# Half of a modulation map moved to dot products on VectorE, and matmuls split at 512 columns

## The chip, the cores and the metric

The kernel runs on one core of one Trainium2 chip. The metric is the device time of one execution in microseconds (us). Three runs of the kernel before took 2802.61, 2808.68 and 2809.1 us, with a median of 2808.68.

## The reference

One step of a four-layer backbone over 512 latent tokens and 128 context tokens, 1024 wide, in float32. The layers' mixers are attention, pooling, a 2-D Fourier transform and attention; each is followed by a gated ConvFFN. Before both parts of a layer the tokens are normalised and modulated, and the result is added through a gate. Cut to what this case touches:

```
def ada_mods(cond, w, b):                      # cond: c for latents, c_ctx for context
    mod = (jax.nn.silu(cond) @ w + b)[:, None, :]       # w: 1024 x 6144 per layer
    return jnp.split(mod, 6, axis=-1)          # shift, scale, gate of both parts

sh1, sc1, g1, sh2, sc2, g2 = ada_mods(cond, ada_w[i], ada_b[i])
x = x + g1 * mixer(modulate(rmsnorm(x, norm_mix[i]), sh1, sc1))
x = x + g2 * conv_ffn(modulate(rmsnorm(x, norm_ffn[i]), sh2, sc2), ...)

def conv_ffn(h, w_in, conv_w, conv_b, w_out):  # w_in 1024 x 5632, w_out 2816 x 1024
    u = h @ w_in                               # then a width-3 convolution over tokens
    gate, val = jnp.split(u, 2, axis=-1)
    return (jax.nn.silu(gate) * val) @ w_out
```

## The kernel before

Tokens lie along the free dimension, 642 columns: latents from column 1 to 512, context from 514 to 641, and two spare columns (0 and 513) that carry the modulation's shift as if it were a token. Channels lie on the 128 partitions, so x and h are eight tiles of 128 channels.

**Units.** The weight matrices are cut into units: 128 output channels with their 8 row groups of 128 (`KT`), or 11 (`HALF`) in the second FFN matrix. SyncE loads a unit into `w_raw` (line 357), two buffers in turn. ScalarE makes its high half `w_hi` (L896, fp32r, a type that TensorE takes in one pass), VectorE the low half `w_lo` (L1200), and TensorE multiplies. `products` issues five matmuls per row group: the high weights with 386 high columns of h (L515), with 386 low columns (L516), with the last 256 columns of both halves side by side (L517, 512 wide), then the low weights with 386 (L518) and 256 columns (L519). The 386 go to one PSUM bank, the rest to the next. Seven units take a `plain` form of six matmuls (L511, L512, three times 386 and 256), whose tail needs no adding: the last of w_o in the two attention layers, the last of w_fnet, and the last of w_out in each layer.

**After a unit.** ScalarE copies the tail's low part out of PSUM (`tail_copy`, L901), VectorE adds it (`add_tails`, L1334) and scales (`rescale`, L1341 and L1343), or for a unit that updates x multiplies by the gate and adds (`update`, L1363).

**An FFN half.** Each layer's FFN is done in two halves. A half has 22 up units, gate and value channels in turn (a pair), and 8 down units of 11 row groups. In `up_step` VectorE rescales unit u, makes `w_lo` of unit u + 2, then adds two taps of the convolution (L1566, L1568) to what ScalarE started (`conv_out`, L1144). After the second unit of a pair it also makes the product of the gate (SiLU on ScalarE, L1150) and the value, and its two halves `f` (L1574 to L1581). The down units read `f`; the first waits for each row group of it (`fl_made`).

**The modulation map.** The columns of `ada_w` come in 24 chunks of 256 a layer (1 MB each, SyncE line 368). `ada_multiply` (L629) multiplies a chunk in plain float32: eight matmuls of 256 columns, four of them beside each other in 32-column strips. Layer 0's chunks run at the start and in its attention; in each FFN half of layers 0 to 2, twelve chunks of the next layer do, one behind the second up unit and one behind every further pair, two at the end of the up units. Then the rows are copied out and turned (`ada_copy`, `ada_turn`), and `ada_add` writes them with the bias into `mods`. `gain` reads them when the next layer begins.

The order on each engine is the order in which the code is written; semaphores do the rest. SyncE issues all transfers in one queue.

Of the kernel before, what the change touches and what calls it, by code (L numbers as in the profile page):

```python
# [27 lines left out]
P = 128  # L28
# [3 lines left out]
LAT0, CTX0 = 1, 514  # L32
NT = 642
TAIL = 256
MAIN = NT - TAIL
# [22 lines left out]
FIRST_PAIRS = FIRST_CHUNKS // 2  # L58
COND_COLS = 62
ROW_COLS = 32  # L60
SHIFT_AT = (0, CTX0 - 1)
SHIFTS = slice(0, CTX0, CTX0 - 1)
# [30 lines left out]
def build(nc, t):  # L93
    with ExitStack() as ctx:
# [14 lines left out]
        ada_rows = sb("ada_rows", [P, AW])  # L109
        cond_act = sb("cond_act", [P, KT, COND_COLS])  # L110
# [49 lines left out]
        with ExitStack() as a:  # L160
# [6 lines left out]
            band = sb("band", [P, 512], F32, a)  # L167
# [71 lines left out]
        cond_in = sem("cond_in")  # L239
        ada_mm = sem("ada_mm")  # L240
# [90 lines left out]
        KEYS = ((128, 384), (0, 384), (0, 384), (0, 256), (128, 256))  # L331
        BLOCKS = ((1, 2, 3), (0, 1, 2, 3), (0, 1, 2, 3), (0, 1, 3), (1,))
        WORK = [(nb, tile) for nb in range(5) for tile in range(KT)]

# [17 lines left out]
        def _(sp):  # L352
# [16 lines left out]

            def chunk_rows(c):  # L370
                return t["ada_w"][c].rearrange("p (k c) -> p k c", k=KT)
# [17 lines left out]
            sp.dma_start(conv[:], t["conv"]).then_inc(conv_in, 16)  # L389
            sp.wait_ge(ada_mm, FIRST_CHUNKS)  # L390

            for layer, kind in enumerate(KINDS):
# [30 lines left out]
                for half in range(2):  # L423
# [6 lines left out]
                    c0 = NCH * (layer + 1) + half * NCH // 2  # L430

                    with sp.Fori(0, HALF // 2) as i:
                        for n in range(4):
                            load_unit(i * 4 + (ub + n), n % 2, KT, looped(t["w_in"], KT, i * 4 + (up_row + n)))
                            if n % 2 and layer + 1 < DEPTH:
                                if kind == "pool":
                                    sp.wait_ge(pool_done, KT)
                                c = i * 2 + (c0 + n // 2)
                                load_chunk(c, n // 2, looped(t["ada_w"], KT, c))
                    load_units(ub + 2 * HALF - 2, 2)  # L440
                    if layer + 1 < DEPTH:
                        for c in range(c0 + HALF - 1, c0 + HALF + 1):
                            load_chunk(c, c % 2, chunk_rows(c))

                    with sp.Fori(0, KT // 2) as i:
                        for n in range(2):
                            load_unit(i * 2 + (ub + 2 * HALF + n), n, HALF,
                                      looped(t["w_out"], HALF, i * 2 + ((2 * layer + half) * KT + n)))
                    if half and layer + 1 < DEPTH and KINDS[layer + 1] == "pool":

                        sp.wait_ge(ada_mm, NCH * (layer + 2))
                        sp.dma_start(ada_w[0][:], t["w_pool"]).then_inc(w_pool_in, 16)
# [8 lines left out]
        def _(pool):  # L461
# [6 lines left out]
            pool.sem_inc(fl_made, 1)  # L468
            for s in range(2):
                pool.memset(u_pad[s][:], 0.0).then_inc(setup_done, 1)  # L470
            pool.memset(rstd[:], 1.0).then_inc(setup_done, 1)

            for layer in range(DEPTH):
                for second in (False, True):
# [6 lines left out]
                    if KINDS[layer] == "attn" and not second:  # L481
# [6 lines left out]
                        for w in range(w0, w0 + 40):  # L488
                            nb, tile = WORK[w - w0]
                            end = KEYS[nb][1] if nb == 4 else 512  # L490
# [3 lines left out]
                            if nb == 4:  # L494
                                pool.wait_ge(t_done, 2 * (w - 2))
# [7 lines left out]
        def _(pe):  # L503
            def products(par, kk, b, first, last, plain=False):
# [3 lines left out]
                wh, wl = w_hi[par][:, kk, :], w_lo[par][:, kk, :]  # L508
                if plain:
                    for n, (w, part) in enumerate(((wh, 0), (wh, 1), (wl, 0))):  # L510
                        pe.matmul(main, w, b[:, part, 0:MAIN], start=(first and n == 0), stop=(last and n == 2))  # L511
                        mm = pe.matmul(wide[:, 0:TAIL], w, b[:, part, MAIN:NT], start=(first and n == 0),  # L512
                                       stop=(last and n == 2))
                    return mm
                pe.matmul(main, wh, b[:, 0, 0:MAIN], start=first, stop=False)  # L515
                pe.matmul(main, wh, b[:, 1, 0:MAIN], start=False, stop=False)  # L516
                pe.matmul(wide, wh, b[:, :, MAIN:NT], start=first, stop=last, skip_group_check=True)  # L517
                pe.matmul(main, wl, b[:, 0, 0:MAIN], start=False, stop=last)  # L518
                return pe.matmul(wide[:, 0:TAIL], wl, b[:, 0, MAIN:NT], start=False, stop=last,  # L519
                                 skip_group_check=True)  # L520
# [140 lines left out]
            for layer, kind in enumerate(KINDS):  # L661
# [4 lines left out]
                if kind == "attn":  # L666
# [22 lines left out]
                    def scores(w):  # L689
# [7 lines left out]
                        for hd in range(2):  # L697
# [4 lines left out]
                            first = TOKEN_BLOCKS[nb] + lo - P  # L702
                            mm = pe.matmul(out[:, lo:hi], q, qkv[rows, K0 + ga, first:first + hi - lo],  # L703
                                           start=True, stop=True)
                            if nb < 4:
                                mm = pe.matmul(out[:, 384:512], q, ck[rows, ga, :], start=True, stop=True)
# [15 lines left out]
                    def values(w):  # L722
# [5 lines left out]
                        for b in BLOCKS[nb]:  # L728
                            for hd in range(2):
                                kv = slice(HD * (2 * ga + hd), HD * (2 * ga + hd + 1))  # L730
                                v = cv[:, kv] if b == 3 else v_tok[:, nb - 1 + b, kv]
# [115 lines left out]
                for half in range(2):  # L847
                    ub = u0 + MIX_UNITS[kind] + half * (2 * HALF + KT)
                    c0 = NCH * (layer + 1) + half * NCH // 2
# [40 lines left out]
        def _(act):  # L890
# [126 lines left out]
            for layer, kind in enumerate(KINDS):  # L1017
                u0 = UNIT0[layer]
                norm(layer, False, KT if layer == 0 else 0 if explicit(layer, False) else KT - 1)
                if kind == "attn":  # L1020
# [24 lines left out]
                    def exps(w):  # L1045
                        nb, tile = WORK[w - w0]
                        lo, hi = KEYS[nb]
                        hi = 512 if nb < 4 else hi
# [691 lines left out]
```

## Time and profile before

| | |
|---|---|
| median of three runs | 2808.68 us |
| profiled execution, its own time | 2805.35 us |
| its span, first to last instruction | 2803.6 us |
| TensorE matmuls (PE) | busy 2705.3 us, 96% |
| TensorE weight loads (PEld) | busy 2448.3 us, 87% |
| VectorE (DVE) | busy 1691.4 us, 60% |
| ScalarE (ACT) | busy 1259.5 us, 45% |
| chain that ended last | PE 80%, DVE 11%, ACT 4%, issue 3% |

Matmuls are pipelined: a row's duration runs from its start to its end, and the next one starts long before that end. What a matmul costs in a sequence is therefore read from start to start, not from its duration. A weight load stands in a row of its own (PEld) and runs beside the matmul before it.

### The profile page before, as it was taken

How to read it: one execution, taken by the hardware profiler on the slowest of the kernel's cores; microseconds unless marked ns; L12 is line 12 of the kernel's file. 1: busy time of each engine (PE TensorE's matmuls, PEld its weight loads, DVE VectorE, ACT ScalarE, POOL GpSimd, SP SyncE). 2: the span in 40 equal slices, each digit the busy share in tenths (PEclk: the TensorE clock that was granted, in tenths of full speed). 3: DMA queues.
4: the chain of work that ended last, by engine and by line, in shares of the span. 5: the costliest groups of instructions: out<-in, count | busy, mean ns of one | idle time of the engine just before them, and what ended most of it. 6: DMA issues, size and time to landing. Idle time of an engine off the chain costs nothing.

```text
span 2803.6 us, 45744 instructions
## 1 busy us (share of the span) xinstructions
PE 2705.3 (96%) x17088; PEld 2448.3 (87%) x17088; DVE 1691.4 (60%) x3134; ACT 1259.5 (45%) x2205; POOL 123.9 (4%) x146
## 2 busy tenths in 40 slices
PE   6989999999998999999899999999998999999999
PEld 5966898998998899989879889998997789999999
DVE  3788467547736773565433775477467947754772
ACT  3478355324425552343323553244245935532441
POOL 1000100000011000000101000000100010000000
PEclk9999999999999999999899999999999999999999
DMA  6233244233421442343202433343221012222222
GB/s 262 60 110 121 84 150 143 93 126 129 139 72 68 135 149 92 137 137 120 75 1 68 137 134 110 108 143 136 67 83 43 2 46 61 75 87 63 70 84 79
DMA packets 62466, 280.35 MB, mean 100 GB/s; under 512 B 7392, under 2 KB 9568, under 8 KB 49632
## 3 DMA queue, kind: packets, MB, share of 16 engines
q1 hardware_dynamic: 62304, 278.05, 29.3%
q8 instruction: 119, 1.95, 0.3%
q14 instruction: 43, 0.35, 0.0%
HBM read 274.87 MB, written 3.15 MB: 99 GB/s over the span
## 4 chain that ended last, share of the span: by engine, by line
PE 80%; DVE 11%; ACT 4%; issue 3%; DMA 1%; DVEq 0%; SPq 0%; ACTq 0%; POOL 0%
PE ps L517 17%; PE ps L515 14%; PE ps L516 13%; PE ps L518 13%; PE ps L519 9%; PE ps L629 3%; PE ps L732 2%; PE ps L718 2%; PE ps L831 2%; ACT conv_out L1144 1%; DVE conv_out L1568 1%; DVE conv_out L1566 1%; PE ps L703 1%; PE ps L576 1%; DVE prob L1475 1%
## 5 line engine op out<-in xcount | busy, mean ns | idle before, releaser
L517 PE MATMUL ps<-h,w_hi 128*128 128x512 f32 x1768 | 701.2, 397 | 0.0
L515 PE MATMUL ps<-h,w_hi 128*128 128x386 f32 x1768 | 612.9, 347 | 11.5 <-DVE h L1271 4.9
L516 PE MATMUL ps<-h,w_hi 128*128 128x386 f32 x1768 | 603.5, 341 | 0.0
L518 PE MATMUL ps<-h,w_lo 128*128 128x386 f32 x1768 | 599.5, 339 | 0.0
L901 ACT ACTIVATE tail_low<-ps 128x256 f32<-128x256 f32 x281 | 107.3, 382 | 926.5 <-PE ps L519 926.5
L519 PE MATMUL ps<-h,w_lo 128*128 128x256 f32 x1768 | 503.7, 285 | 0.0
L519 PEld LDWEIGHTS ps<-h,w_lo 128*128 128x128 f32 x1768 | 334.1, 189 | 79.8
L1200 DVE TENSOR_TENSOR w_lo<-w_raw,w_hi 128x1024 fp32r<-128x1024 f32 (+1 forms) x288 | 377.8, 1312 | 31.4 <-ACT w_hi L896 26.8
L515 PEld LDWEIGHTS ps<-h,w_hi 128*128 128x128 f32 x1768 | 339.6, 192 | 42.1 <-issue 28.6
L896 ACT ACTIVATE w_hi<-w_raw 128x1024 fp32r<-128x1024 f32 (+1 forms) x288 | 323.5, 1123 | 42.1 <-DVE x L1363 21.6
L1363 DVE SCALAR_TENSOR_TENSOR x<-ps,mods,x 128x385 f32<-128x385 f32 (+2 forms) x102 | 58.1, 581 | 462.6 <-PE ps L519 440.3
L516 PEld LDWEIGHTS ps<-h,w_hi 128*128 128x128 f32 x1768 | 336.6, 190 | 0.0
L517 PEld LDWEIGHTS ps<-h,w_hi 128*128 128x128 f32 x1768 | 334.8, 189 | 0.0
L518 PEld LDWEIGHTS ps<-h,w_lo 128*128 128x128 f32 x1768 | 334.2, 189 | 0.0
L1566 DVE SCALAR_TENSOR_TENSOR conv_out<-u_pad,conv,conv_out 128x642 f32<-128x642 f32 x176 | 156.4, 889 | 208.8 <-ACT conv_out L1144 208.8
L517 PE MATMUL ps<-f,w_hi 128*128 128x512 f32 x660 | 260.5, 395 | 0.0
L1139 ACT ACTIVATE u_pad<-scaled 128x512 f32<-128x512 f32 x352 | 178.9, 557 | 143.1 <-DVE scaled L1343 135.6
L515 PE MATMUL ps<-f,w_hi 128*128 128x386 f32 x660 | 225.0, 341 | 4.1 <-DVE f L1581 3.2
L516 PE MATMUL ps<-f,w_hi 128*128 128x386 f32 x660 | 224.5, 340 | 0.0
L518 PE MATMUL ps<-f,w_lo 128*128 128x386 f32 x660 | 222.2, 337 | 0.0
L1341 DVE TENSOR_TENSOR scaled<-ps,rstd 128x386 f32<-128x386 f32 x200 | 111.7, 558 | 136.4 <-PE ps L519 135.1
L519 PE MATMUL ps<-f,w_lo 128*128 128x256 f32 x660 | 186.5, 283 | 0.0
(149 smaller groups left out, 3677.5 us busy)
## 6 DMA issues: line engine op xcount, KB each, us to landing
ada_w<-in_ada_w SPq DMA_DIRECT2D x90, 1024.0 KB, 5.6
w_raw<-in_w_in SPq DMA_DIRECT2D x176, 512.0 KB, 3.6
w_raw<-in_w_out SPq DMA_DIRECT2D x64, 704.0 KB, 4.1
w_raw<-in_w_qkv SPq DMA_DIRECT2D x24, 512.0 KB, 3.6
w_raw<-in_w_o SPq DMA_DIRECT2D x16, 512.0 KB, 3.6
first_w<-in_ada_w SPq DMA_DIRECT2D x6, 1024.0 KB, 14.6
w_raw<-in_w_fnet SPq DMA_DIRECT2D x8, 512.0 KB, 3.6
x<-in_x SPq DMA_DIRECT2D x1, 2568.0 KB, 10.4
```

What stands on the lines that cost most here:

```text
L515: pe.matmul(main, wh, b[:, 0, 0:MAIN], start=first, stop=False)
L516: pe.matmul(main, wh, b[:, 1, 0:MAIN], start=False, stop=False)
L517: pe.matmul(wide, wh, b[:, :, MAIN:NT], start=first, stop=last, skip_group_check=True)
L518: pe.matmul(main, wl, b[:, 0, 0:MAIN], start=False, stop=last)
L519: return pe.matmul(wide[:, 0:TAIL], wl, b[:, 0, MAIN:NT], start=False, stop=last, skip_group_check=True)
L629: mm = pe.matmul(out[0][32 * j:32 * j + 32, :], cond_act[:, 4 * r + j, bass.ds(b * 2, ROW_COLS)], weights[:, 4 * r + j, :], start=(first a ...
L896: act.activation(w_hi[par][:, 0:k, :], w_raw[par][:, 0:k, :], ACT.Copy).then_inc(hi_made, 1)
L901: act.activation(tail_low[par][:], ps[:, 2 * par + 1, TAIL:2 * TAIL], ACT.Copy).then_inc(tail_copied, 1)
L1139: op = act.activation(u_pad[par][:, at + 1:at + 1 + n], scaled[par][:, at:at + n], ACT.Identity, bias=scaled[par][:, SHIFT_AT[cnd]:SHIFT_A ...
L1200: dve.tensor_tensor(w_lo[par][:, 0:k, :], w_raw[par][:, 0:k, :], w_hi[par][:, 0:k, :].bitcast(F32), ALU.subtract).then_inc(lo_made, 1)
L1341: dve.tensor_tensor(scaled[par][:, 0:MAIN], ps[:, 2 * par, 0:MAIN], rstd[:, 0:MAIN], ALU.mult)
L1566: own.link(dve.scalar_tensor_tensor(conv_out[par][:], u_pad[par][:, 0:NT], cw(0), conv_out[par][:], ALU.mult, ALU.add))
```

## The change

**Columns.** Latents now stand in columns 0 to 511, the two shift columns are 512 and 513, context is unchanged. The split moves from 386 + 256 to 512 + 130, so latents fill one PSUM bank. `products` issues the 260 columns of both tails first, then twice 512 with the high weights, then 130 and 512 with the low ones. In the plain form it is 130, 130, 512, 512, 130, 512. `rescale`, `add_tails`, `update` and the tail copy follow the new widths, and the attention's mask and key columns are laid out anew, so that the last block of tokens has its keys in columns 128 to 383 and the cached ones before them.

**The map.** In the FFN halves of layers 0 to 2 TensorE multiplies 6 chunks instead of 12, behind the second up unit and behind the next five pairs. The other 12 tiles of 128 outputs come as rows: `ada_t` is the map transposed, a row tile is 128 outputs on the partitions and 1024 inputs along the free dimension (512 KB). VectorE makes two dot products with the conditioning `cond_wide` (latents' and context's, spread over all partitions), and adds the bias into `mods`. Six row tiles stand in the up units (one in every fourth, the last behind the last gate unit), six behind the first six down units, in the chunk buffers.

```
-LAT0, CTX0 = 1, 514
+LAT0, CTX0 = 0, 514
 NT = 642
-TAIL = 256
-MAIN = NT - TAIL
+MAIN = 512
+TAIL = NT - MAIN
...
+PE_CHUNKS = 6
+ROW_TILES = NCH - CT * PE_CHUNKS
+UP_ROWS = ROW_TILES // 2
...
+            def load_up_row(k, layer, half):
+
+                sp.wait_ge(row_used, k + (rows_in(layer, half) + 1))
+                sp.dma_start(row_w[:], row_of(k, layer, half)).then_inc(row_in, 16)
+
+            def load_down_row(j, layer, half):
+
+                sp.wait_ge(row_used, rows_in(layer, half) + UP_ROWS + max(j - 1, 0) + 1)
+                sp.dma_start(down_row(j % 2), row_of(UP_ROWS + j, layer, half)).then_inc(down_row_in[j % 2], 16)
...
+            sp.dma_start(cond_wide[:], t["cond_wide"]).then_inc(wide_in, 16)
...
+                low, high = b[:, 1, 0:MAIN], b[:, 0, 0:MAIN]
                 if plain:
...
+                    pe.matmul(wide[:, 0:TAIL], wh, b[:, 1, MAIN:NT], start=first, stop=False)
+                    pe.matmul(wide[:, 0:TAIL], wh, b[:, 0, MAIN:NT], start=False, stop=False)
+                else:
+                    pe.matmul(wide[:, 0:2 * TAIL], wh, b[:, :, MAIN:NT], start=first, stop=last, skip_group_check=True)
+                pe.matmul(main, wh, low, start=first, stop=False)
+                pe.matmul(main, wh, high, start=False, stop=False)
+                pe.matmul(wide[:, 0:TAIL], wl, b[:, 0, MAIN:NT], start=False, stop=last, skip_group_check=not plain)
+                return pe.matmul(main, wl, high, start=False, stop=last)
...
-                            if n % 2 and n < 2 * HALF - 1:
+                            if n % 2 and n // 2 < PE_CHUNKS:
                                 b = n // 2
                                 ada_multiply(batch, b, b % 2, chunk_turn(c0 + b))
-                        ada_multiply(batch, HALF - 1, (HALF - 1) % 2, chunk_turn(c0 + HALF - 1))
-                        ada_multiply(batch, HALF, HALF % 2, chunk_turn(c0 + HALF))
...
+                    act.activation(cond_wide[:], cond_wide[:], ACT.Silu).then_inc(wide_made, 1)
...
+            def ada_dots(k, row, layer, half):
...
+                dve.wait_ge(row_put, r + 1)
+                dve.tensor_tensor_reduce(
+                    out=ps[:, INV_LAT:INV_CTX + 1, :].rearrange("p b n -> p (b n)"), in0=row,
+                    in1=cond_wide[:, 0, :], scale=1.0, scalar=0.0, op0=ALU.mult, op1=ALU.add, accum_out=dots[:, 0:1])
+                dve.tensor_tensor_reduce(
+                    out=row, in0=row, in1=cond_wide[:, 1, :], scale=1.0, scalar=0.0,
+                    op0=ALU.mult, op1=ALU.add, accum_out=dots[:, 1:2]).then_inc(row_used, 1)
...
+                dve.tensor_tensor(dst, dots[:], bias, ALU.add).then_inc(row_put, 1)
...
                             up_step(i * 4 + (ub + n), n % 2, i * 4 + (v0 + n), i * 2 + (v0 + n) // 2,
                                     i * 2 + n // 2, KT)
+                            if n == 0 and not last:
+                                up_dots(i, layer, half)
...
                         split_next(ud + n)
                         if n == 0 and not last:
-                            ada_add(batch, layer + 1, half * NCH // 2, NCH // 2)
+                            ada_add(batch, layer + 1, half * NCH // 2, PE_CHUNKS)
+                        if not last:
+                            down_dots(n, n, 0, layer, half)
```

TensorE in the kernel before, at the end of the last up unit of layer 0's first FFN half: the last row group, the last two chunks of the map, and the start of the first down unit (`h` are the normalised tokens, `f` the gated product).

```order
L515 MATMUL ps<-h,w_hi 128x386
L516 MATMUL ps<-h,w_hi 128x386
L517 MATMUL ps<-h,w_hi 128x512
L518 MATMUL ps<-h,w_lo 128x386
L519 MATMUL ps<-h,w_lo 128x256
L629 MATMUL ps<-ada_w,cond_act 32x256 x16
L515 MATMUL ps<-f,w_hi 128x386
```

The same place on TensorE in the changed kernel.

```order
L576 MATMUL ps<-h,w_hi 128x260
L577 MATMUL ps<-h,w_hi 128x512
L578 MATMUL ps<-h,w_hi 128x512
L579 MATMUL ps<-h,w_lo 128x130
L580 MATMUL ps<-h,w_lo 128x512
L576 MATMUL ps<-f,w_hi 128x260
```

A row group has five matmuls as before, of other widths and in another order, and the chunks between the up and the down units are gone.

VectorE in the kernel before, from the convolution of the first unit of a pair to the scaling of the second, in the loop over up units.

```order
L1566 SCALAR_TENSOR_TENSOR conv_out<-u_pad,conv,conv_out 128x642
L83 ISA
L1568 ISA
L1568 SCALAR_TENSOR_TENSOR conv_out<-u_pad,conv,conv_out 128x642
L1340 REGISTER_ALU
L1341 TENSOR_TENSOR scaled<-ps,rstd 128x386
```

The same place on VectorE in the changed kernel, in the first pair of each turn of the loop (a turn has two pairs).

```order
L1657 SCALAR_TENSOR_TENSOR conv_out<-u_pad,conv,conv_out 128x642
L1287 ISA
L1299 REGISTER_ALU
L1300 ISA ps,dots<-row_w,cond_wide 128x1024
L1300 ISA dots 128x1
L1303 ISA row_w,dots<-row_w,cond_wide 128x1024
L1303 ISA dots 128x1
L1306 REGISTER_ALU
L1312 ISA
L1312 REGISTER_ALU
L1312 TENSOR_TENSOR mods<-dots,ada_bias 128x2
L1433 REGISTER_ALU
```

Two dot products (L1300, L1303), the reads of their sums and the add (L1312) now stand between the convolution of the first unit and the scaling of the second.

## Rows read from the trace of the kernel before

**Rows 1.** Page, busy us and share; then the core's span and granted clock.
```profile
PE 2705.3 (96%) x17088; PEld 2448.3 (87%) x17088; DVE 1691.4 (60%) x3134; ACT 1259.5 (45%) x2205; POOL 123.9 (4%) x146
...
core 0: 2803.6 us, clock 0.984
```

**Rows 2.** Waits of TensorE: for whom, us in total, times, longest.
```profile
PE ps L515 <- DVE w_lo L1200: 3.5, 9, 1.3
...
PE ps L515 <- DVE f L1581: 3.2, 2, 1.6
```

**Rows 3.** Groups of TensorE instructions by form: count, busy us, mean ns, idle before.
```profile
L515 PE MATMUL ps<-h,w_hi 128*128 128x386 f32 x1768 | 612.9, 347 | 11.5 <-DVE h L1271 4.9 <-DVE w_lo L1200 2.6 <-DVE h L1530 1.8
...
L515 PE MATMUL ps<-f,w_hi 128*128 128x386 f32 x660 | 225.0, 341 | 4.1 <-DVE f L1581 3.2 <-DVE w_lo L1200 0.9
```

**Rows 4.** Timeline of TensorE, one row group: start us, duration us, instruction.
```profile
902.91 0.28 PE L519 MATMUL ps<-h,w_lo 128*128 128x256 f32 x1
903.03 0.34 PE L515 MATMUL ps<-h,w_hi 128*128 128x386 f32 x1
903.21 0.34 PE L516 MATMUL ps<-h,w_hi 128*128 128x386 f32 x1
903.38 0.39 PE L517 MATMUL ps<-h,w_hi 128*128 128x512 f32 x1
903.61 0.34 PE L518 MATMUL ps<-h,w_lo 128*128 128x386 f32 x1
903.78 0.29 PE L519 MATMUL ps<-h,w_lo 128*128 128x256 f32 x1
903.91 0.34 PE L515 MATMUL ps<-h,w_hi 128*128 128x386 f32 x1
```

**Rows 5.** Timeline of TensorE's weight loads around ten matmuls of two columns.
```profile
112.16 1.21 PEld L576 LDWEIGHTS ps<-two_heads,sq 128*128 128x128 f32 x10
113.29 0.19 PEld L515 LDWEIGHTS ps<-h,w_hi 128*128 128x128 f32 x1
113.40 0.19 PEld L516 LDWEIGHTS ps<-h,w_hi 128*128 128x128 f32 x1
```

**Rows 6.** Timeline of TensorE around two chunks of the modulation map.
```profile
900.83 0.28 PE L519 MATMUL ps<-h,w_lo 128*128 128x256 f32 x1
901.04 1.07 PE L629 MATMUL ps<-ada_w,cond_act 128*32 128x256 f32 x16
...
902.32 0.34 PE L516 MATMUL ps<-h,w_hi 128*128 128x386 f32 x1
...
917.34 0.44 PE L515 MATMUL ps<-h,w_hi 128*128 128x386 f32 x1
```

**Rows 7.** Groups of VectorE instructions by form: count, busy us, mean ns, idle before.
```profile
L1475 DVE CUSTOM_DVE_ANT_0 prob<-ps,band 128x512 f32<-128x512 f32 x96 | 65.6, 683 | 13.5 <-PE ps L706 13.5
...
L1268 DVE TENSOR_TENSOR h<-mods,h 128x2 fp32r<-128x2 f32 x48 | 18.9, 393 | 14.9 <-ACT h L976 14.9
...
L1475 DVE DVE_READ_ACCUMULATOR2_ANT stat<- 128x1 f32 x160 | 13.3, 83 | 0.0
...
L1475 DVE CUSTOM_DVE_ANT_0 prob<-ps,band 128x128 f32<-128x128 f32 x32 | 9.0, 283 | 2.0 <-PE ps L703 1.8
```

**Rows 8.** Timeline of VectorE over two pairs of up units.
```profile
897.88 0.56 DVE L1341 TENSOR_TENSOR scaled<-ps,rstd 128x386 f32<-128x386 f32 x1 [0.22 <-DVE rstd L1288]
...
904.80 0.42 DVE L1334 TENSOR_TENSOR tail<-ps,tail_low 128x256 f32<-128x256 f32 x1 [0.61 <-ACT tail_low L901]
...
914.12 1.22 DVE L1200 TENSOR_TENSOR w_lo<-w_raw,w_hi 128x1024 fp32r<-128x1024 f32 x1
...
927.36 0.55 DVE L1341 TENSOR_TENSOR scaled<-ps,rstd 128x386 f32<-128x386 f32 x1
```

**Rows 9.** Page, transfers: KB each, median us from issue to landing.
```profile
ada_w<-in_ada_w SPq DMA_DIRECT2D x90, 1024.0 KB, 5.6
```

More of the change, by code:

```diff
@@ L239, in build @@
         cond_in = sem("cond_in")
+        wide_in = sem("wide_in")
+        wide_made = sem("wide_made")
+        row_in = sem("row_in")
+        down_row_in = [sem(f"down_row_in{s}") for s in range(2)]
+        row_used = sem("row_used")
+        row_put = sem("row_put")
         ada_mm = sem("ada_mm")
@@ L440, in _ @@
-                    load_units(ub + 2 * HALF - 2, 2)
[L441 to L448, printed above, removed]
+                    more = layer + 1 < DEPTH
@@ new lines, in _, with load_up @@
+                    q0 = chunks_in(layer, half)
+                    with_chunks = PE_CHUNKS // 2 if more else 0
+                    def load_up(i, base, n):
+                        load_unit(i * 4 + (ub + base + n), n % 2, KT,
+                                  looped(t["w_in"], KT, i * 4 + (up_row + base + n)))
+                    if more:
+                        with sp.Fori(0, with_chunks) as i:
+                            for n in range(4):
+                                load_up(i, 0, n)
+                                if n == 0:
+                                    load_up_row(i, layer, half)
+                                if n % 2:
+                                    if rows_in(layer, half):
+                                        sp.wait_ge(row_used, rows_in(layer, half) + 1)
+                                    if kind == "pool":
+                                        sp.wait_ge(pool_done, KT)
+                                    load_chunk(i * 2 + (q0 + n // 2), n // 2,
+                                               looped(t["ada_w"], KT, i * 2 + (c0 + n // 2)))
@@ new lines, in _ @@
+                    with sp.Fori(0, HALF // 2 - with_chunks) as i:
+                        for n in range(4):
+                            load_up(i, 4 * with_chunks, n)
+                            if more and n == 0:
+                                load_up_row(i + with_chunks, layer, half)
+                    load_units(ub + 2 * HALF - 2, 2)
+                    if more:
+                        load_up_row(UP_ROWS - 1, layer, half)
+                        sp.wait_ge(ada_mm, q0 + PE_CHUNKS)
@@ L449, in _ @@
+                    for n in range(KT):
+                        load_units(ub + 2 * HALF + n, 1)
+                        if more and n >= 2:
+                            load_down_row(n - 2, layer, half)
                     if half and layer + 1 < DEPTH and KINDS[layer + 1] == "pool":
-                        sp.wait_ge(ada_mm, NCH * (layer + 2))
+                        sp.wait_ge(ada_mm, chunks_in(layer + 1, 0))
+                        sp.wait_ge(row_used, rows_in(layer + 1, 0) + 1)
                         sp.dma_start(ada_w[0][:], t["w_pool"]).then_inc(w_pool_in, 16)
@@ L705, in scores @@
                             if nb < 4:
-                                mm = pe.matmul(out[:, 384:512], q, ck[rows, ga, :], start=True, stop=True)
+                                mm = pe.matmul(out[:, CACHED[nb]:CACHED[nb] + P], q, ck[rows, ga, :],
+                                               start=True, stop=True)
                             mm.then_inc(s_done, 1)
@@ L1240, in gain @@
                 dve.wait_ge(ada_done, FIRST_PAIRS + (1 if layer == 0 else 2 * layer + second))
+                if layer:
+                    dve.wait_ge(row_put, rows_in(layer - 1, second) + ROW_TILES + 1)
                 sc = 32 if second else 8
@@ L1596, in _ @@
                         up_step(ub + n, n % 2, v0 + n, (v0 + n) // 2, n // 2, HALF, None if last else batch)
+                        if n == 2 * HALF - 2 and not last:
+                            up_dots(UP_ROWS - 1, layer, half)
                     ud = ub + 2 * HALF
@@ L1606, in _ @@
                             split_lo(i * 2 + (ud + 4 + n), n, HALF)
+                            if not last:
+                                down_dots(i * 2 + (2 + n), n, i + 1, layer, half)
                     early = half and not last and not explicit(layer + 1, False)
```

99 lines of the change are left out of this document (56 added, 43 removed).

## The prediction

> **What bounds the kernel now.** I read the busy shares first, then who TensorE waits for, then the order of time inside one FFN half. TensorE is busy 96% of a span of 2803.6 us at a granted clock of 0.984, VectorE 60% [rows 1]. TensorE almost never waits for what VectorE hands it in the FFN: 3.5 us for the low halves of weights (nine times) and 3.2 us for the gated tiles (twice), in the whole span [rows 2]. So what TensorE issues is the time, and an edit is worth what it takes from or adds to TensorE's own sequence, as long as VectorE stays just ahead.
>
> Nearly all of that sequence is one group of five matmuls per 128 rows of weights, each with a weight load of its own. There are 1768 + 660 = 2428 such groups [rows 3], and 68 more in the seven units that take the six-matmul form (3 x 8 + 4 x 11 by the code). One group runs from 903.03 to 903.91, 0.88 us; start to start a matmul of 386 columns takes 0.17 to 0.18, one of 512 takes 0.23, one of 256 takes 0.12 to 0.13 [rows 4]. That is (0.23 - 0.12) / 256 = 0.00043 us a column and about 0.01 fixed. The next load starts when a matmul starts and is hidden behind it.
>
> **The change on TensorE: the split at 512.** The columns do not change: 3 x 386 + 512 + 256 = 1926 before, 260 + 3 x 512 + 130 = 1926 after, with five loads each. What changes is that one slot is now 130 columns wide. By the column price it would take 130 x 0.00043 + 0.01 = 0.067. But the load for the matmul behind it can only hide there, and rows show what a load of 128 x 128 takes when nothing covers it: ten loads for matmuls of two columns start at 112.16 and the load after them at 113.29, so 0.113 each [rows 5]. That following load is an fp32r one of this very loop, and the next begins 0.11 later, at 113.40 [rows 5]. Loads are not skipped where the weights stay (both w_lo matmuls of a group have theirs). So I take 0.112 for the slot, 0.045 more than its columns: 2428 x 0.045 = 109 us. In the six-matmul form (3 x 130 + 3 x 512) three slots are narrow: 68 x 3 x 0.045 = 9 us. The trace holds no fp32r matmul under 256 columns, so the bounds are wider: 0.033 a group (80 us, and 7 in the other form) if the slot's own fixed part is larger, 0.060 (146 and 12) if the pairs of 512 columns run at the dearest starts seen. I take the middle because the load's price stands in the loop itself.
>
> The Trainium skill, page "TensorE: Matmul & The Clock Gate", section "Back-to-back issue gap", has about 81 ns per matmul for a sustained stream of load and matmul pairs at 128 columns. By it the narrow slot would cost 0.014 a group, 34 us in all, and not 109; the 0.113 of the trace is against it here, and the trace decides.
>
> **The modulation map, TensorE's side.** Before, each half of layers 0 to 2 multiplies 12 chunks for the next layer; after, 6. One chunk: from the last matmul of a unit at 900.83 to the second of the next at 902.32 are 1.49, where without a chunk it is 0.13 + 0.18 = 0.31 [rows 4, 6]; so 1.18 us, and 36 chunks less are 43 us. The two chunks that stood between the last up unit and the first down unit go as well.
>
> **The map, VectorE's side.** Each half gets 12 row tiles: two dot products over 1024 columns and a small add. A tensor_tensor_reduce of 512 columns takes 0.683 and of 128 takes 0.283, 1.04 ns a column, so 1024 cost 1.22; with a read of the accumulator at 0.083 each and an add of two columns at 0.39 one row tile is 3.0, with the gaps between dependent instructions 3.1 [rows 7]. 72 of them are 223 us of VectorE. Six stand in the down units: there VectorE has some 10 us a unit and the split for the next unit goes ahead of the dots, so they cost nothing; uncovered they would be 3.1 each.
>
> The six in the up units are another matter. VectorE starts the first unit of a pair at 897.88 and the same step two pairs later at 927.36: 29.5 us for four units, without a long pause, since each step waits for ScalarE's convolution start and then works [rows 8]. The new tile widths change this by 126 x 1.04 ns = +0.13 and twice -0.13 a unit, -0.5 in four. One row tile adds 3.1, of which some 0.6 falls into the wait for the tail copy at 904.80 [rows 8]. That makes 31.5. TensorE needs 32 x 0.925 = 29.6 for four units, and 2 x 1.18 more while pairs carry a chunk: 32.0. So VectorE keeps up in the first six pairs and falls behind in the last five, which have no chunk but three row tiles (units 12, 16, 20): 5 x 14.5 + 3 x 2.5 = 80 against 74, 6 us. The split of the next weights ends at 915.34 and TensorE takes them up at 917.34 [rows 6, 8]: 2 us of slack. What is late next is w_lo, then the gated tile of the last pair, which the first down unit wants at its last group. I take 4 us a half, six halves: 24 us. Bounds: 0, if the pauses behind ScalarE swallow the dots, and 55, nine a half.
>
> **What I cost at nothing.** A unit's update goes from three writes to two and ScalarE's tail copy from 256 columns to 130: both wait for TensorE. The row loads are half the size of a chunk's 1024 KB, which land in 5.6 us [rows 9]; a row is asked for four units (up) or a unit and more (down) ahead. On SP the loads of w_raw stand behind the waiting row load, and that waits for dots which are four units old; if they were late, w_raw would be, and TensorE with it. The wide conditioning is 1 MB more at the start, issued last there, and its SiLU runs on ScalarE while TensorE works on the first up unit; uncovered, a landing of 5.6 us once.
>
> **Sum.** +109 + 9 - 43 + 24 = +99. The profiled execution took 2805.4 us, so 2904; the median of the runs shown, 2808.7, lies 3.3 above it, so 2908. With the low bounds 80 + 7 - 43 + 0 = +44 (2853), with the high ones 146 + 12 - 43 + 55 = +170 (2979).
>
> **Rivals.**
> First, the narrow slot costs only its columns and VectorE swallows the dots: then the groups stay at 0.88, and 43 us are won, 2766. For it: 128 x 512 and 128 x 386 do follow their columns, and VectorE has 40% of the span free. Against it: the 0.113 of a load, and VectorE's unbroken chain. It decides where a group grows by less than 43 / 2428 = 0.018, a slot under 0.085. The 81 ns of the page named above would be just inside: 34 + 3 - 43 = -6.
> Second, the slot costs its columns but VectorE sets the pace: at 0.88 four units are 28.2, with chunks 30.6, against 31.5. Per half 2.5 x 3.3 + 3 x 0.9 = 11, six halves 66: -43 + 66 = +23, 2832. The even chain speaks for it, the load against it.
> Third, fp32r under 256 columns falls to the way of the fp32 products, which appear as two load-and-matmul records each (16 for the eight of a chunk [rows 6]). Two passes behind exposed loads are 0.225 a slot: 0.158 x 2428 = 384, and 68 x 3 x 0.158 = 32; VectorE is then well covered: -43 + 416 = +373, 3182. For it: no fp32r matmul here is narrower than 256. Against it: 256 and 386 lie on one line with 512, with no step in sight.
>
> **Chances.** The forecast's case 0.80, the first rival 0.06, the second 0.05, the third 0.07, something else 0.02. Faster by over 0.3% comes from the first alone, 0.06; within 0.3%, about what can be told from no change here, 0.03 from the gap between the first and the second; slower 0.91. The likeliest case's own range is 2850 to 2980. It leaves out more than 2 in 10 with its own tails, so the range goes down to 2825 and takes in the second rival: 2825 to 2980.
>
> **What would show it.** In the changed profile the w_lo matmul of 512 should start 0.11 behind the narrow one, and a group should take 0.92 to 0.93; at 0.88 the first or second rival holds, at over 1.0 the third. Weight loads behind the narrow slot should start at once and the 512 matmul behind them last longer than its neighbours. TensorE should wait for w_lo and f in units 12 to 21 and at the first down unit, some 24 us in total; with no such rows the dots are covered. 60 chunks should be left of 96. The forecast is wrong if the groups do not lengthen, or if VectorE's waits exceed 55 us.

## The result and the profile after

The changed kernel takes 2869.61 us (median of 4 runs, 2868.32 to 2870.72), the kernel before 2807.64 beside it: a ratio of 1.0224, 95% interval 1.0206 to 1.0241, 62 us slower. The forecast was 2908, +99, so the sign is right, the time lies inside the range, and 37 us of the sum did not come. The profiled executions differ as the medians do: a span of 2866.5 us against 2803.6.

Page of the changed kernel, busy us, share and instructions; the core's row; the shares of the chain that ended last.

```profile
PE 2781.0 (97%) x16512; PEld 2330.0 (81%) x16512; DVE 1821.6 (64%) x3406; ACT 1213.5 (42%) x2197; POOL 125.9 (4%) x146
...
core 0: 2866.5 us, clock 0.984
...
PE 92%; DVE 5%; ACT 1%; issue 1%; DMA 1%; POOL 0%; SPq 0%; DVEq 0%; ACTq 0%
```

VectorE has 130 us more work than in [rows 1] and yet its part of the chain fell from 11% to 5%: TensorE sets nearly all of the time now. The granted clock is the same, so the clock is next to no part of the 62 us.

The groups of the product by form (L576 to L580 are the new five), then TensorE's timeline over one row group, and its weight loads there.

```profile
L580 PE MATMUL ps<-h,w_lo 128*128 128x512 f32 x1792 | 800.0, 446 | 0.0
L577 PE MATMUL ps<-h,w_hi 128*128 128x512 f32 x1792 | 714.4, 399 | 0.0
L579 PE MATMUL ps<-h,w_lo 128*128 128x130 f32 x1792 | 400.4, 223 | 0.0
```

```profile
470.83 0.28 PE L576 MATMUL ps<-h,w_hi 128*128 128x260 f32 x1
470.95 0.40 PE L577 MATMUL ps<-h,w_hi 128*128 128x512 f32 x1
471.18 0.39 PE L578 MATMUL ps<-h,w_hi 128*128 128x512 f32 x1
471.41 0.22 PE L579 MATMUL ps<-h,w_lo 128*128 128x130 f32 x1
471.46 0.45 PE L580 MATMUL ps<-h,w_lo 128*128 128x512 f32 x1
471.75 0.28 PE L576 MATMUL ps<-h,w_hi 128*128 128x260 f32 x1
```

```profile
470.49 0.19 PEld L580 LDWEIGHTS ps<-h,w_lo 128*128 128x128 f32 x1
470.60 0.19 PEld L576 LDWEIGHTS ps<-h,w_hi 128*128 128x128 f32 x1
470.83 0.19 PEld L577 LDWEIGHTS ps<-h,w_hi 128*128 128x128 f32 x1
```

One group takes 0.92 here (470.83 to 471.75), where it took 0.88 in [rows 4]. Over all groups the medians from start to start are 121, 235, 233, 60 and 282 ns in the order of the code, 930 together, against 176, 178, 232, 175 and 121, together 883, before. The narrow matmul hands over after 0.06, what its 130 columns cost. The price appears one matmul later: L580 lasts 446 ns against 399 of its neighbour with as many columns, and 0.28 pass until the next starts. The load for L580 starts with the narrow matmul at 470.49, and the load for the next group follows only 0.11 behind it, at 470.60, beside L580's columns. So 60 + 282 = 342 ns, which is 0.11 for the exposed load and 0.23 for 512 columns. No run takes a load away: that the 0.11 is the load's rests on these starts and on the 0.113 a load in [rows 5].

TensorE's waits for w_lo and f in the whole span, answering [rows 2], and VectorE over two pairs of up units, the first with a row tile, answering [rows 8].

```profile
PE ps L576 <- DVE w_lo L1261: 0.8, 1, 0.8
```

```profile
454.28 0.69 DVE L1434 TENSOR_TENSOR scaled<-ps,rstd 128x512 f32<-128x512 f32 x1 [0.54 <-PE ps L580]
...
459.86 1.23 DVE L1300 CUSTOM_DVE_ANT_0 ps<-row_w,cond_wide 128x1024 f32<-128x1024 f32 x1
461.00 1.22 DVE L1303 CUSTOM_DVE_ANT_0 row_w<-row_w,cond_wide 128x1024 f32<-128x1024 f32 x1
462.48 0.16 DVE L1312 TENSOR_TENSOR mods<-dots,ada_bias 128x2 f32 x1 [0.26 <-DVE dots L1303]
462.59 0.69 DVE L1434 TENSOR_TENSOR scaled<-ps,rstd 128x512 f32<-128x512 f32 x1
...
470.62 0.68 DVE L1434 TENSOR_TENSOR scaled<-ps,rstd 128x512 f32<-128x512 f32 x1
...
484.64 0.68 DVE L1434 TENSOR_TENSOR scaled<-ps,rstd 128x512 f32<-128x512 f32 x1
```

There is one wait for w_lo, at 57 us and so before the first FFN, and none for f: the waits that the forecast gave 24 us to are not there. A row tile costs VectorE 462.59 - 459.86 = 2.7 us. The pair without one takes 484.64 - 470.62 = 14.0, the pair with one 16.3, so four units take 30.4. TensorE needs 32 x 0.93 = 29.8, and 32 while chunks run. VectorE falls back 0.6 in four units at most, and only at the end of a half.

**Where the 62 us are**, from the starts of all matmuls: 2428 groups x 0.047 = +114; the six-matmul form +6.5; 36 chunks less -44 (-37 on their own rows, -7 on the products beside them); waits of the kernel before that are gone -15; attention and the sums -4; some +5 on the product's rows that I could not resolve. Of the 15 us some 8 stood in the last layer's FFN, which has no chunks, so that VectorE fell behind there [rows 2 hold part of it]; some 4 where an FFN begins, and 3 in a stretch at 1.2 GHz.

### The profile page after: what moved, and what is told of

The parts are those of the page before. It is cut to its first block, busy times and chain, and to the rows that moved or that the text cites. A ratio compares the mean times of both kernels' runs of the same rounds, so it can differ in the third digit from the quotient of the medians.

```text
span 2866.5 us, 44939 instructions
## 1 busy us (share of the span) xinstructions
PE 2781.0 (97%) x16512; PEld 2330.0 (81%) x16512; DVE 1821.6 (64%) x3406; ACT 1213.5 (42%) x2197; POOL 125.9 (4%) x146
## 4 chain that ended last, share of the span: by engine, by line
PE 92%; DVE 5%; ACT 1%; issue 1%; DMA 1%; POOL 0%; SPq 0%; DVEq 0%; ACTq 0%
PE ps L580 24%; PE ps L577 20%; PE ps L578 20%; PE ps L576 11%; PE ps L579 5%; PE ps L689 2%; PE ps L794 2%; PE ps L779 2%; PE ps L893 2%; PE ps L763 1%; PE ps L636 1%; DVE prob L1565 1%; PE ps L830 1%; DVE h L1364 1%; DVE prob L1583 1%
## 5 line engine op out<-in xcount | busy, mean ns | idle before, releaser
L580 PE MATMUL ps<-h,w_lo 128*128 128x512 f32 x1792 | 800.0, 446 | 0.0
L577 PE MATMUL ps<-h,w_hi 128*128 128x512 f32 x1792 | 714.4, 399 | 0.0
L578 PE MATMUL ps<-h,w_hi 128*128 128x512 f32 x1792 | 709.5, 396 | 0.0
L576 PE MATMUL ps<-h,w_hi 128*128 128x260 f32 x1768 | 511.6, 289 | 6.1 <-DVE h L1364 2.1
L961 ACT ACTIVATE tail_low<-ps 128x130 f32<-128x130 f32 x281 | 78.1, 278 | 1001.4 <-PE ps L580 1001.4
L580 PEld LDWEIGHTS ps<-h,w_lo 128*128 128x128 f32 x1792 | 337.9, 189 | 79.7
L579 PE MATMUL ps<-h,w_lo 128*128 128x130 f32 x1792 | 400.4, 223 | 0.0
L576 PEld LDWEIGHTS ps<-h,w_hi 128*128 128x128 f32 x1768 | 339.4, 192 | 23.7 <-issue 14.8
L580 PE MATMUL ps<-f,w_lo 128*128 128x512 f32 x704 | 313.2, 445 | 0.0
L577 PE MATMUL ps<-f,w_hi 128*128 128x512 f32 x704 | 280.5, 398 | 0.0
L578 PE MATMUL ps<-f,w_hi 128*128 128x512 f32 x704 | 277.5, 394 | 0.0
L1434 DVE TENSOR_TENSOR scaled<-ps,rstd 128x512 f32<-128x512 f32 x200 | 137.6, 688 | 130.1 <-PE ps L580 129.0
L576 PE MATMUL ps<-f,w_hi 128*128 128x260 f32 x660 | 188.2, 285 | 0.0
L542 POOL TENSOR_TENSOR sq_sum<-sq_sum,sq 128x642 f32<-128x642 f32 x56 | 106.1, 1894 | 1803.4 <-ACT sq L992 1702.8
```

Source lines behind the costliest of these rows:

```text
L542: pool.tensor_tensor(sq_sum[:], sq_sum[:], sq[kk % 2][:], ALU.add).then_inc(sq_added, 1)
L576: pe.matmul(wide[:, 0:2 * TAIL], wh, b[:, :, MAIN:NT], start=first, stop=last, skip_group_check=True)
L577: pe.matmul(main, wh, low, start=first, stop=False)
L578: pe.matmul(main, wh, high, start=False, stop=False)
L580: return pe.matmul(main, wl, high, start=False, stop=last)
L961: act.activation(tail_low[par][:], ps[:, 2 * par + 1, TAIL:2 * TAIL], ACT.Copy).then_inc(tail_copied, 1)
```

## The experiments

The theory after the result: the price is the 130-column slot alone, the dots cost nothing because the slower groups leave VectorE time. The rivals: the new order of the matmuls costs something; the dots cost their 24 us and something else gives them back.

### One half of the change at a time

`split_only` keeps all chunks on TensorE and takes the columns edit; `dots_only` keeps 386 + 256 and takes the map.

```
split_only:
-LAT0, CTX0 = 1, 514
+LAT0, CTX0 = 0, 514
...
-TAIL = 256
-MAIN = NT - TAIL
+MAIN = 512
+TAIL = NT - MAIN
...
dots_only:
+PE_CHUNKS = 6
+ROW_TILES = NCH - CT * PE_CHUNKS
...
+                                up_dots(i, layer, half)
```

> The columns edit alone (split at 512, tails first), all chunks of the map still on TensorE. Theory: the 130-column slot is bound by the exposed weight load, 0.047 us more a group (0.930 against 0.883 start to start in the two traces), 2428 x 0.047 = 114, and 6.5 in the six-matmul form; the slower pace and shorter tails take away about 15 us of waits for VectorE (last layer's FFN, entry of the FFNs): +105 us, ratio 1.037. Rival: those 15 us were won by the dots edit, then +120, ratio 1.043. Rival: the slot follows its columns and the loss is in the dots, then within 10 us of before.

> The map edit alone, on the old split at 386 + 256 (two unused blocks are a little smaller to make room). Theory: 36 chunks x 1.18 = 43 us go from TensorE; VectorE's chain over four units is about 29.3 with the old tails, +2.7 for a row tile = 32, against 30.6 for TensorE with chunks and 28.2 without: about 10 us of waits a half, so -43 + 60 = +17 us, ratio 1.006. Rival: VectorE swallows the dots here as well: -43 us, ratio 0.985.

Measured: `split_only` 2914.02 against 2804.81, 1.0385 (1.0368 to 1.0403), +109, near the 105 of the theory and below the rival's 120; `dots_only` 2827.32, 1.0071 (1.0054 to 1.0088), +22. The rival's 43 us won are refuted: alone, the map makes the kernel slower. Its waits for w_lo and f, its core row, TensorE at a first down unit, and VectorE at the scaling of a unit and of the one two pairs later:

```profile
PE ps L577 <- DVE w_lo L1263: 27.4, 39, 2.2
PE ps L577 <- DVE f L1674: 21.9, 8, 3.2
...
core 0: 2825.2 us, clock 0.977
...
527.18 0.66 PE L577 MATMUL ps<-f,w_hi 128*128 128x386 f32 x1 [3.13 <-DVE f L1674]
527.63 0.53 PE L578 MATMUL ps<-f,w_hi 128*128 128x386 f32 x1
527.96 0.63 PE L579 MATMUL ps<-f,w_hi 128*128 128x512 f32 x1
...
441.02 0.55 DVE L1436 TENSOR_TENSOR scaled<-ps,rstd 128x386 f32<-128x386 f32 x1
...
472.09 0.55 DVE L1436 TENSOR_TENSOR scaled<-ps,rstd 128x386 f32<-128x386 f32 x1
```

These are the waits that I had forecast, for w_lo and then f: 49 us here and 7 in [rows 2], so +42; by the starts of the matmuls the products wait 48 us more. Behind the wait of 3.13 us the two matmuls of 386 columns hand over after 0.45 and 0.33 instead of 0.18: the granted clock is at 1.2 GHz. The clock has two levels, 1.2 and 2.4 GHz, so a mean of 0.977 over the execution means that 2 x (1 - 0.977) x 2825 = 130 us were at 1.2 GHz, against 2 x 0.016 x 2804 = 90 in the kernel before. Half of the difference, 20 us, is the most that this can cost, as TensorE may be waiting in part of it. By the starts it is 10: inside the stretches at 1.2 GHz the products come 20 us behind their median pace here and 10 in the kernel before. -43 + 48 + 10 = +15, measured +22; the other 7 stay open. So the two edits do not add up: 109 + 22 is not 62. Here four units take VectorE 31.1 us (441.02 to 472.09) and TensorE 28.2 with groups of 0.88, so VectorE is late; in the changed kernel it is 30.4 against 29.8, which is nearly covered.

### The width of the narrow slot

The kernel before with one number changed (to 194, in `tail130` to 130, and the wide matmul cut to it); the order of the matmuls is the old one.

```
-TAIL = 256
+TAIL = 194
...
-                pe.matmul(wide, wh, b[:, :, MAIN:NT], ...)
+                pe.matmul(wide[:, 0:2 * TAIL], wh, b[:, :, MAIN:NT], ...)
```

> The kernel before with one number changed: tail 194 columns instead of 256, main 448, old order of the five matmuls, no dots. The narrow slot has 194 columns, 0.095 by the column price. Theory of the load: the slot takes 0.112, 0.017 more a group: 2428 x 0.017 = 41, a few in the six-matmul form, less some waits for VectorE: +35 to +45 us, ratio 1.014. Rival, a step in the rate under 256 columns: as much as at 130 columns or more, +100 us and over. Rival, columns only: no change.

> The kernel before with tail 130 and main 512 in the old order (tail matmul last, 260 columns in the middle), latents still from column 1, no dots. Theory of the load: as split_only, +105 us, ratio 1.037, whichever matmul stands behind the narrow one. Rival: the order matters (narrow first was needed), then it differs from split_only by over 15 us.

Measured: `tail194` 2841.61, 1.0127 (1.0110 to 1.0144), +37, group 905 ns (+22, and 2428 x 0.022 = 53; the 16 between are about as much as the slower groups of the changed kernel take from old waits); `tail130` 2910.80, 1.0378 (1.0360 to 1.0395), +106, group 930 ns. TensorE's timeline over one group of `tail194`:

```profile
699.78 0.25 PE L519 MATMUL ps<-h,w_lo 128*128 128x194 f32 x1
699.87 0.39 PE L515 MATMUL ps<-h,w_hi 128*128 128x448 f32 x1
700.09 0.37 PE L516 MATMUL ps<-h,w_hi 128*128 128x448 f32 x1
```

The narrow matmul hands over after 0.09, and the one behind it after 0.22. The width of `tail130` in the old order costs what the whole columns edit costs (+106 and +109), so the new order is worth nothing that these runs show. And the price follows a floor under the slot: 256 columns take 0.121 and pay nothing, 194 take 0.09 and pay 22 ns, 130 take 0.06 and pay 47. The floor is near 0.11 both times, which is what the theory of the load wants; a step in the rate under 256 columns would have cost as much at 194 as at 130.

### What the dots cost on the path

`dots_short` cuts all dots to 16 columns; `dots_twice` puts two further dots over 1024 columns into each of the 36 up row tiles.

```
dots_short:
-                    out=row, in0=row, in1=cond_wide[:, 1, :], scale=1.0, scalar=0.0,
+                    out=row[:, 0:16], in0=row[:, 0:16], in1=cond_wide[:, 1, 0:16], scale=1.0, scalar=0.0,
...
dots_twice:
-                ada_dots(k, row_w[:], layer, half)
+                ada_dots(k, row_w[:], layer, half, 1 + EXTRA)
...
```

> The changed kernel with its 72 row tiles' dot products over 16 columns instead of 1024 (most of the sum for half of the map is left out); waits, transfers and adds stay. Theory: at the changed kernel's slower TensorE pace (29.8 us for four units) VectorE's chain with a row tile (13.7 + 16.3 = 30.0) is covered, so taking some 2.3 us a tile away gives nothing: within 3 us of the changed kernel, ratio to the kernel before 1.022. Rival, the term of the prediction: the dots cost 24 us of waits there, then 2846 us, ratio 1.014.

> The changed kernel with two more dot products of 1024 columns in each of the 36 row tiles that stand in the up units, about 2.7 us more each, 97 us of VectorE in all. Theory: the cover at this pace is used up, so most of what is added in the six halves' pairs without a chunk now shows: four units take VectorE 32.7 against 29.8 for TensorE (32.1 with chunks), about 7 us a half: +35 to +50 us on the changed kernel, in waits for w_lo and f; ratio to the kernel before 1.036. Rival: VectorE has room to spare (64% busy), then under 10 us more.

Measured: `dots_short` 2869.19, 1.0233 (1.0216 to 1.0250), the changed kernel's time; `dots_twice` 2952.76, 1.0529 (1.0511 to 1.0547), +83 on the changed kernel. So the length of the dots in all 72 row tiles of the change costs nothing on the path that the interval of some 5 us would show, but the next 72 dots, 72 x 1.22 = 88 us of VectorE, cost 83: nearly everything, where I expected 35 to 50. Waits in the FFN and core row of `dots_twice`:

```profile
PE ps L578 <- DVE w_lo L1263: 34.0, 31, 2.5
PE ps L578 <- DVE f L1676: 27.3, 6, 4.8
...
core 0: 2956.1 us, clock 0.978
```

61 us of waits, and 2 x 0.022 x 2956 = 130 us at 1.2 GHz against 92 in the changed kernel, at most 19 us lost (17 by the starts of its products): some 80 together. My estimate had let chunks cover part of it and had left out the clock. The changed kernel stands just where VectorE's spare time in the up units ends.

### A better place for the dots

The slot is dear and the up units are full, so `dots_down` keeps 386 + 256 and puts all 12 row tiles of a half into its first six down units, two behind each, with the 6 chunks spread over the up units.

```
+                            if n % 4 == 1:
+                                b = n // 4
+                                ada_multiply(batch, b, b % 2, chunk_turn(c0 + b))
...
+            down_dots(n, n, 0, layer, half)
```

> A version meant to beat both: the old split at 386 + 256; half of the map as dot products, but all twelve row tiles of a half behind its first six down units, two a unit, and none in the up units; the six chunks left are spread, behind every second pair, the last behind the last up unit. Theory: the 43 us of 36 chunks come out, since a down unit takes 9.7 us and VectorE needs about 9.1 with two row tiles, and the up units' pace is 14.7 a pair with a chunk in every second against a VectorE chain of 14.5: -38 to -45 us, ratio 0.985. Rival: the dots delay the low halves of weights in the down units or the waits at the first down unit stay (22 us in the run with dots on the old split): -20 us or less.

Measured: 2784.32 against 2803.99, 0.9928 (0.9912 to 0.9945): 20 us faster than the kernel before, not the 38 to 45 of my theory; the rival's -20 or less is what came. Waits of TensorE in it (L620 sums squares), then VectorE and GpSimd in a down unit of a second half, and VectorE at the start of two later ones (L1437):

```profile
PE ps L620 <- POOL sq_sum L524: 13.5, 3, 8.8
PE ps L559 <- DVE w_lo L1245: 10.1, 12, 4.1
PE ps L555 <- DVE w_lo L1245: 6.1, 3, 2.1
```

```profile
782.46 1.62 DVE L1245 TENSOR_TENSOR w_lo<-w_raw,w_hi 128x1408 fp32r<-128x1408 f32 x1 [1.66 <-ACT w_hi L940]
783.13 2.38 POOL L524 TENSOR_TENSOR sq_sum<-sq_sum,sq 128x642 f32<-128x642 f32 x1 [9.38 <-ACT sq L1225]
784.00 2.60 DVE L1281 CUSTOM_DVE_ANT_0 ps<-ada_w,cond_wide 128x1024 f32<-128x1024 f32 x1
786.52 1.22 DVE L1284 CUSTOM_DVE_ANT_0 ada_w<-ada_w,cond_wide 128x1024 f32<-128x1024 f32 x1
...
816.09 0.62 DVE L1437 SCALAR_TENSOR_TENSOR x<-ps,mods,x 128x385 f32 x1 [0.19 <-issue]
...
828.09 0.62 DVE L1437 SCALAR_TENSOR_TENSOR x<-ps,mods,x 128x385 f32<-128x385 f32 x1
```

The first dot takes 2.60 us here and 1.22 elsewhere. It starts inside GpSimd's add to the sum of squares, which exists only in second halves (it feeds the next layer's norm), and ends 786.60 - 785.51 = 1.09 behind the add's end, about one dot's length. VectorE needs 12.0 us a down unit there (816.09 to 828.09), TensorE 11 x 0.88 = 9.7, and from the third unit on w_lo is late. That was read from the trace; the next four runs test it.

The stretch stands in the changed kernel's trace already. This is the first dot of its down units, 1.22 us each in the prediction:

```profile
L1300 DVE CUSTOM_DVE_ANT_0 ps<-ada_w,cond_wide 128x1024 f32<-128x1024 f32 x36 | 64.8, 1800 | 0.0
```

The mean is 1.80 us, and the longest, in the second halves, take 2.61. With one row tile a down unit VectorE has the time for it, so it costs nothing there (`dots_short`).

### Which half pays

`dots_first` keeps 12 row tiles in a layer's first half and leaves 4 in the second, with 10 chunks on TensorE there. `dots_second` is the mirror, with as many row tiles and chunks in all (the two values below).

```
-PE_CHUNKS = 6
+PE_CHUNKS = (6, 10)
+PE_CHUNKS = (10, 6)
```

> dots_down with uneven halves: in a layer's first FFN half 12 row tiles as there (two behind each of the first six down units) and 6 chunks on TensorE; in the second half only 4 row tiles (two behind each of the first two down units) and 10 chunks, behind up units 1, 3, ..., 19. Against dots_down 12 chunks more are on TensorE, 12 x 1.18 = +14 us. Theory (the stretching of dot products and of GpSimd's square sums by each other, which the trace of dots_down shows in second halves alone, cost what was missing there): the second halves' waits for w_lo and for the square sums, some 8 us in each of three layers, go: -20 + 14 - 24 = about -30 us against the kernel before, and -10 against dots_down. Rival (the row tiles cost the same in both halves): -20 + 14 - 8 = about -14 us, and +6 against dots_down. It is slower than before if the extra chunks in the second half meet another limit.

> The mirror of dots_first: 4 row tiles and 10 chunks in a layer's first FFN half, 12 row tiles and 6 chunks in the second. As many row tiles and chunks in all as in dots_first. Theory (stretching in second halves alone): the waits of dots_down stay, and the 12 further chunks cost 12 x 1.18 = +14: about -6 us against the kernel before, some 24 us behind dots_first. Rival (both halves alike): the same time as dots_first, about -14.

Measured: `dots_first` 2772.32 against 2805.99, 0.9878 (0.9862 to 0.9895), -34; `dots_second` 2797.50, 0.9968 (0.9958 to 0.9978), -8. The same work in the other half costs 25 us more; the rival wanted equal times. `dots_first` is the fastest version here that leaves nothing out, 1.2% below the kernel before. Its waits of TensorE are those of the kernel before again ([rows 2], where f and w_lo had 3.2 and 3.5):

```profile
PE ps L622 <- POOL sq_sum L526: 7.6, 2, 3.8
PE ps L561 <- DVE f L1655: 3.9, 2, 2.0
PE ps L561 <- DVE w_lo L1247: 3.6, 9, 1.5
...
core 0: 2768.0 us, clock 0.986
```

24 chunks less at 1.18 are 28 us. In the profiled execution the granted clock was 0.986 against 0.984 in [rows 1], 0.002 x 2768 = 5.5 us; whether that is the rest of the 34 was not tested.

### What stretches the dot

`dots_quiet` is `dots_down` with GpSimd's adds over 16 columns; `sums_short` is the kernel before with the same edit, its yardstick.

```
-  pool.tensor_tensor(sq_sum[:], sq_sum[:], sq[kk % 2][:], ALU.add)
+  pool.tensor_tensor(sq_sum[:, 0:16], sq_sum[:, 0:16], sq[kk % 2][:, 0:16], ALU.add)
```

> dots_down with GpSimd's adds to the sum of squares over 16 columns instead of 642 (most of that sum is left out, with the same number of instructions, so the norms are others). Theory (the dot products and GpSimd's adds stretch each other): the first dot of a pair in a second half goes from 2.60 back to the 1.22 us of the others, the down units there from 12.0 to some 9.7 us, and TensorE's waits in the second halves go. Against dots_down about -20 us for that, and what the shorter adds give the kernel before too (sums_short measures it). Rival (ScalarE's squares or the transfers stretch them): the first dots stay at 2.60 us, and it stands to dots_down as sums_short to the kernel before.

> The kernel before with the same short adds on GpSimd (most of the sum of squares is left out), the yardstick of dots_quiet. TensorE waits 15.7 us for the sums in the kernel before, and of each of the eight sums the last adds stand on the path: both theories expect -8 to -16 us against the kernel before.

Measured: `sums_short` 2787.00 against 2803.69, 0.9939 (0.9922 to 0.9955), -17; `dots_quiet` 2752.65, 0.9815 (0.9799 to 0.9831), -51. Against its yardstick it gains 34, where `dots_down` gains 20 against the kernel before: the adds took some 14 us, each of the two gains being known to some 5. They are not all of the 25 us between `dots_first` and `dots_second`; the rest was not tested (the granted clock differs too, 0.986 and 0.977 in the profiled executions). The first dots by form, in `dots_down` and then in `dots_quiet`, and of `dots_quiet` also GpSimd's adds by form and VectorE and GpSimd in down units of a second half:

```profile
L1281 DVE CUSTOM_DVE_ANT_0 ps<-ada_w,cond_wide 128x1024 f32<-128x1024 f32 x72 | 109.1, 1516 | 1.2
```

```profile
L1281 DVE CUSTOM_DVE_ANT_0 ps<-ada_w,cond_wide 128x1024 f32<-128x1024 f32 x72 | 88.9, 1234 | 1.2
...
L524 POOL TENSOR_TENSOR sq_sum<-sq_sum,sq 128x16 f32<-128x16 f32 x56 | 29.4, 526 | 1788.3 <-ACT sq L976 1668.1 <-ACT sq L1225 120.2
...
777.60 1.63 DVE L1245 TENSOR_TENSOR w_lo<-w_raw,w_hi 128x1408 fp32r<-128x1408 f32 x1 [1.66 <-ACT w_hi L940]
778.28 1.03 POOL L524 TENSOR_TENSOR sq_sum<-sq_sum,sq 128x16 f32<-128x16 f32 x1 [10.65 <-ACT sq L1225]
779.14 1.25 DVE L1281 CUSTOM_DVE_ANT_0 ps<-ada_w,cond_wide 128x1024 f32<-128x1024 f32 x1
...
796.43 0.62 DVE L1437 SCALAR_TENSOR_TENSOR x<-ps,mods,x 128x385 f32 x1 [0.95 <-issue]
...
807.19 0.62 DVE L1437 SCALAR_TENSOR_TENSOR x<-ps,mods,x 128x385 f32 x1 [0.19 <-issue]
```

With ScalarE's squares and the transfers unchanged the dot is back at 1.25, so it is GpSimd's add that stretched it. The down units of `dots_quiet` still take VectorE 10.8 us (796.43 to 807.19), not the 9.7 that I expected: 9 of the 43 us of its 36 chunks are still missing, and where all of them went stays open. `sums_short` gave 17 us where I had 8 to 16: the eight sums stand more on the path than the 7.6 us of TensorE's waits for them tell. The waits for h where an FFN begins hang on them too: 4.9 us in four waits [rows 3], of which one of 0.3 is left.

## Why the prediction was right or wrong, point by point

- **The slot: right in price, wrong in one sign.** 0.045 a group was forecast, 0.047 measured; `split_only` gives +109 in all, but that it meets the forecast's 109 is chance: the slots cost 114 + 6.5 there, and old waits that went give the rest back. The section on what would show it put the next matmul's start 0.11 behind the narrow one: it is 0.06, and the stall stands in the matmul after it. The other two signs there held: loads behind the narrow slot start at once, and the 512 matmul behind it lasts longer.
- **The Trainium skill's 81 ns.** Its page "TensorE: Matmul & The Clock Gate", section "Back-to-back issue gap", has some 81 ns per matmul for sustained pairs at 128 columns. Here a matmul of 130 columns costs some 110 (60 of its own and 47 to 50 in the next), and 194 columns already pay. This trace and `tail194` are against it for these 4-byte weights.
- **The six-matmul form:** 9 forecast, 6.5 measured. **The chunks:** -43 forecast, -44 measured, with the products beside them counted in.
- **VectorE's waits: the step that failed.** +24 was taken, from bounds of 0 and 55; `dots_short` shows 0, the low bound, and beyond it 15 us of old waits went, which I had not counted at all. The pace was mis-sized twice. A row tile takes 2.7 and not 3.1, since the small add takes 0.16 and the nearest row, an add of two columns at 0.39 [rows 7], had other operands. And a pair without a row tile takes 14.0 instead of the 14.5 that I derived from 29.5 for two pairs [rows 8] less 0.25 for the widths. Four units came to 30.4 instead of 31.5, and only 0.6 of that is over TensorE's pace.
- **The missing 37 us** are that step: 24 + 15 = 39, and the other terms miss by some 2 together.
- **The rivals.** The first one (the slot costs only its columns, 2766) fell with the slot, the third (two passes, 3182) too. The second had VectorE at the pace with groups of 0.88: `dots_only` comes near that kernel, at +22 where I had +23. Its mechanism is real, and only the dear slot kept it out of this kernel. That the two numbers agree is in part luck: its waits were 48 us and not 66, and the clock, which it left out, took 10.
- **The clock.** No term of the sum had it. In the changed kernel it costs nothing, but where VectorE is late it adds some 10 us (`dots_only`) and 17 (`dots_twice`) on top of the waits.

## What to carry to other kernels

In these runs a matmul too narrow to hide the next weight load cost about 0.11 us, with 130 columns and with 194; look for such a floor by the start-to-start time of the matmul behind it, not of the narrow one. Work moved to an engine with a low busy share is free only up to the pace of the stage it lands in: compare period with period (for four units VectorE's 31.1 us against TensorE's 28.2 in `dots_only`, 30.4 against 29.8 in the changed kernel), and ask which stage has the gap (the down units had it). Two edits that change the same pace must be measured apart and together.

## What the runs showed of the hardware that was not expected

- **VectorE and GpSimd held each other up.** A dot product with both inputs in SBUF went from 1.22 to 2.60 us when it began inside GpSimd's add, and back to 1.25 when that add was short. It goes the other way too: the add over 16 columns still took 1.03 us behind the split of weights on VectorE (777.60 to 779.23), and 0.53 in the mean of all 56. The Trainium skill, page "SBUF — State Buffer", section "Who interferes with whom", has this as an exclusive lock: a VectorE instruction with two SBUF inputs contends with a GpSimd instruction that reads SBUF, and the order of issue decides which of them is blocked. The trace agrees: the dot ended 1.09 us behind the add's end, about its own length, as if it had stood still until then. By this rule I could have asked before `dots_down` what GpSimd does in the second halves, and found the 2.61 us in the changed kernel's trace.
- **A wait can cost more than its own length.** After TensorE had waited 3.13 us until 527.18 its matmuls of 386 columns handed over after 0.45 and 0.33 instead of 0.18; in all, `dots_only` spent some 40 us more at 1.2 GHz than the kernel before, and its products lost 10 us more there.
- **The add of two columns** took 0.16 us with its operands here, and 0.39 in the nearest row before.
